# Stick-breaking attention: units in rising order of key blocks, and projections spread over pairs with a free unit between them

## The chip, the cores and the metric

The kernel runs on one core of a Trainium2 chip. The metric is device time in microseconds (us) of one execution of the whole layer; lower is better. PE is TensorE, DVE is VectorE, ACT is ScalarE, POOL is GpSimd, and SP is the queue that issues most DMAs.

## What is computed

A decoder layer on 1024 tokens of width 1024, in float32: RMSNorm, an input projection, eight heads of stick-breaking attention beside a pooling branch, an output projection, a top-4-of-32 mixture of experts, and a final RMSNorm. The change touches the attention alone, which is, cut to what matters (64 columns per head, query blocks of 128):

```python
z = einsum('bhqd,bhkd->bhqk', qi, kf) * scale
causal = key_pos[None, :] < q_pos[:, None]
log_1m_beta = where(causal, log_sigmoid(-z), 0.0)
shifted = pad(log_1m_beta[..., 1:], ((0, 0), (0, 0), (0, 0), (0, 1)))
tail = cumsum(shifted, axis=3, reverse=True)
weights = where(causal, exp(log_sigmoid(z) + tail), 0.0)
out = einsum('bhqk,bhkd->bhqd', weights, vf)
```

So a query block i needs the keys of blocks 0 to i, and its work grows with i + 1.

## The kernel before

The program runs in stages with a barrier between each two: project (norm, pooling, values), attend (the stage that is changed), project_out, route, experts, combine. Each engine has its own instruction list, in a written order, and semaphores tie the lists together.

In attend, heads are taken in four pairs (hp 0 to 3). A unit n is one query block i of one head; a pair has 16 units, two heads for each of eight query blocks, and p is a unit's place in its pair. The order of the blocks is the list ORDER in line 344. Every float32 product is made in three passes of a high and a low part (`three_passes`), so each operand has to be split: ACT copies the high part, and DVE or POOL subtracts it from the original.

Per unit n the engines do this:
- PE, in its iteration n: `scores(n + 2)` (three passes for each piece of up to 512 keys), then eight matmuls of a projection of q and k for a later pair, then `transposes(n)` (one per key block, in groups of up to four), `fold_values(n - 2)`, `values(n - 1)` (one matmul per key block).
- ACT, in its iteration n: `qk_high` when a projection has just ended, `split` of new weights when one is due, `half_copy(n - 2)`, `take(n - 3)`, `copies(n)` (the high part of the transposed weights), `sigmoids(n + 2)` (two per piece).
- POOL: two masks of 128 columns on what the sigmoids made (L513), and its share of the splits (L505).
- DVE, in its iteration n: `weights(n)` (a scan, L555, and a product, L558), `lows(n - 1)` (L543), `sum_parts(n - 2)` (L549), and `qk_low` (L529) after `qk_high`.

A projection is one of q (i = 0) or k (i = 1) for one half of the tokens, 24 matmuls of 512 columns into a PSUM bank. A pair has four (r % 4), each spread over three units by eight matmuls (L607), at p 0 to 11 without a pause, and all for the next pair. The four of pair 0 stand ahead of the first unit, each in its own bank. All later ones share the one bank `pj`, so that a new projection waits until the last one was read by `qk_low`:

```python
if r >= PROJ:
    pe.wait_ge(qk_lo_ok, r)
```

`qk_high` and `qk_low` of a projection run in iteration p = 3, 6, 9 or 12 of ACT and DVE, and the next projection begins in PE's iteration of the same number. In `scores` PE waits for all four projections of its pair: `pe.wait_ge(qk_lo_ok, PROJ * hp + PROJ)`. There are three score banks, two transpose banks (group q waits for `lows` of group q - 2), and two buffers of `stay`.

Of the kernel before, what the change touches and what calls it, by code (L numbers as in the profile page):

```python
# [16 lines left out]
F32 = mybir.dt.float32  # L17
# [4 lines left out]
ALU = mybir.AluOpType  # L22
# [6 lines left out]
KO = D // P  # L29
TT = T // P  # L30
# [310 lines left out]
def attend(nc, k, w_in, h_hi, h_lo, v_all, attn):  # L341

    PER_PAIR = 2 * TT
    ORDER = [4, 3, 5, 2, 6, 1, 7, 0]
    units = [(hp, i, h) for hp in range(PAIRS) for i in ORDER for h in range(2)]
    N = len(units)
# [6 lines left out]
    WT, BETA, SCORES, AHEAD = 4, 3, 3, 2  # L353
    PROJ = 4
    STEPS = 3 * KO
    PER_UNIT = 8
    UNITS_PER_PART = STEPS // PER_UNIT
    PROJ_UNITS = PROJ * UNITS_PER_PART
    assert PER_UNIT * UNITS_PER_PART == STEPS and PROJ_UNITS <= PER_PAIR - AHEAD
    SPLIT_AT = {7: (0, 0), 9: (0, 1), 13: (1, 0), 15: (1, 1)}  # L360
    half_k = lambda i, f: (slice(None), i, slice(f * KO // 2, (f + 1) * KO // 2))
    with ExitStack() as c:
# [25 lines left out]
        def pj_bank(r):  # L388
            return (pj, *sc)[r] if r < PROJ else pj

        with nc.Block() as block:

            @block.sync
            def _(sp):
                for hp in range(PAIRS):
                    for i in range(2):
                        if hp:
                            sp.wait_ge(wq_lo_ok[i], 2 * hp)
                        sp.dma_start(w_qk[:, i], w_in[0, :, i * QKV + hp * P:i * QKV + (hp + 1) * P]
                                     .rearrange("(k p) n -> p k n", p=P)).then_inc(w_qk_in[i], 16)  # L400

            @block.scalar
            def _(act):
                def split(hp, i, f):

                    if f == 0:
                        act.wait_ge(w_qk_in[i], 16 * hp + 16)
                        if hp:
                            act.wait_ge(pj_full, PROJ * (hp - 1) + 2 * i + 2)
                    part = half_k(i, f)  # L410
                    nc.scalar.activation(wq_hi[part], w_qk[part], ACT.Copy).then_inc(wq_hi_ok[i], 1)

                def qk_high(r):

                    hp, i, half = r // PROJ, r % PROJ // 2, r % 2
# [46 lines left out]
                for i in range(2):  # L462
                    for f in range(2):
                        split(0, i, f)
                v_high(0)
                for r in range(PROJ):
                    qk_high(r)
                    if r % 2:
                        for f in range(2):
                            split(1, r // 2, f)  # L470
                for n in range(AHEAD):
                    sigmoids(n)
                for n in range(N):
                    hp, p = divmod(n, PER_PAIR)
                    if hp + 1 < PAIRS:
                        if 0 < p <= PROJ_UNITS and p % UNITS_PER_PART == 0:
                            qk_high(PROJ * (hp + 1) + p // UNITS_PER_PART - 1)
                        if p == 5:
                            v_high(hp + 1)
                    if hp + 2 < PAIRS and p in SPLIT_AT:  # L480
                        split(hp + 2, *SPLIT_AT[p])
# [13 lines left out]
            @block.gpsimd  # L495
            def _(pool):
                for i in range(2):
                    last = nc.gpsimd.memset(stay[i][:, T:T + 1], 1.0)
                last.then_inc(one_ok, 1)

                def split(hp, i, f):

                    part = half_k(i, f)
                    pool.wait_ge(wq_hi_ok[i], 2 * hp + f + 1)
                    nc.gpsimd.tensor_tensor(wq_lo[part], w_qk[part], wq_hi[part].bitcast(F32), ALU.subtract).then_inc(wq_lo_ok[i], 1)  # L505

                for f in range(2):
                    split(0, 1, f)
                for n, (hp, i, _) in enumerate(units):
                    p = n % PER_PAIR  # L510
# [4 lines left out]
                    if n in (0, 1):  # L515
                        split(1, 1, n)
                    if hp + 2 < PAIRS and p in SPLIT_AT:
                        split(hp + 2, *SPLIT_AT[p])

            @block.vector  # L520
            def _(dve):
                nc.vector.tensor_tensor(fold[:], k["ident"][:, 0:HD], k["ident"][:, HD:P], ALU.add).then_inc(fold_ok, 1)

                def qk_low(r):

                    hp, i, half = r // PROJ, r % PROJ // 2, r % 2
# [33 lines left out]

                def first_split(hp):

                    for f in range(2):
                        part = half_k(0, f)
                        dve.wait_ge(wq_hi_ok[0], 2 * hp + f + 1)
                        nc.vector.tensor_tensor(wq_lo[part], w_qk[part], wq_hi[part].bitcast(F32), ALU.subtract).then_inc(wq_lo_ok[0], 1)

                first_split(0)
                dve.wait_ge(one_ok, 1)
                v_low(0)  # L570
                for r in range(PROJ):
                    qk_low(r)
                    if r == 1:
                        first_split(1)
                for n in range(N):
                    hp, p = divmod(n, PER_PAIR)
                    weights(n)
                    if n >= 1:
                        lows(n - 1)
                    if n >= 2:  # L580
                        sum_parts(n - 2)
                    if hp + 1 < PAIRS:
                        if 0 < p <= PROJ_UNITS and p % UNITS_PER_PART == 0:
                            qk_low(PROJ * (hp + 1) + p // UNITS_PER_PART - 1)
                        if p == 5:
                            v_low(hp + 1)
                lows(N - 1)
# [4 lines left out]
            def _(pe):  # L592
                pe.wait_ge(fold_ok, 1)

                def projection(r, steps):

                    hp, i, half = r // PROJ, r % PROJ // 2, r % 2
# [55 lines left out]

                for r in range(PROJ):
                    projection(r, range(STEPS))
                for n in range(AHEAD):
                    scores(n)
                for n in range(N):
                    hp, p = divmod(n, PER_PAIR)
                    if n + AHEAD < N:  # L660
                        scores(n + AHEAD)
                    if hp + 1 < PAIRS and p < PROJ_UNITS:
                        r, s = divmod(PER_UNIT * p, STEPS)
                        projection(PROJ * (hp + 1) + r, range(s, s + PER_UNIT))
                    transposes(n)
                    if n >= 2:
                        fold_values(n - 2)
                    if n:
                        values(n - 1)
# [934 lines left out]
```

## Time and profile before

| | |
|---|---|
| Median of three runs | 2335.42 us (2334.43 to 2335.97) |
| The profiled execution | 2338.23 us, its span 2336.5 us |
| PE busy | 2181.4 us, 93% of the span |
| DVE busy | 1702.1 us, 73% |
| ACT busy | 1412.2 us, 60% |
| POOL busy | 700.0 us, 30% |
| attend, from its first DVE instruction to its last ACT instruction | 128.11 to 477.38 us |
| its first scan | at 164.07 us |

The profiled execution is one run, 2.8 us above the median of the timed ones; 1.7 us of it lie outside the span. Times in the rows are counted from the span's start. The first scan ends what stands ahead of the first unit, so attend has about 36 us of preparation and 313 us of units.

### The profile page before, as it was taken

To read this page: it belongs to the slowest core of one execution; us is meant where nothing else is said; L and a number is where in the kernel's file an instruction comes from. 1 tells how busy PE (TensorE), PEld (TensorE's weight loads), DVE (VectorE), ACT (ScalarE), POOL (GpSimd) and SP (SyncE) were. 2 spreads that over 40 slices of the span, in tenths; PEclk is the share of its full clock that TensorE was granted. 3 is DMA by queue.
4 is the path that set the end of the run, shared out by engine and by line. 5 is a ranking of instruction groups with operands and counts; after the bars stand their busy time and mean duration, and the time that the engine had idled before them with its cause. 6 is when DMAs were issued, how large, how long until landed. Compare 5 with 4: busy or idle time off the path is not lost. (4 is left out here: it accounts for less than half of the span.)

```text
span 2336.5 us, 41223 instructions
## 1 busy us (share of the span) xinstructions
PE 2181.4 (93%) x14022; PEld 1887.3 (81%) x14023; DVE 1702.1 (73%) x1939; ACT 1412.2 (60%) x2035; POOL 700.0 (30%) x595
## 2 busy tenths in 40 slices
PE   7978888979689999999999999999999999999993
PEld 5756676758558899898998888999898998888992
DVE  4236756743457799887997777899887998777892
ACT  5134544531136687686876676877686776666872
POOL 0012211100013354343543333454343533333440
PEclk9989978579769999999999999999999999999997
DMA  4120000051268799988997788999898998777974
GB/s 140 37 63 10 10 1 1 1 200 44 93 238 265 240 307 299 290 267 266 307 296 240 244 247 275 288 323 300 277 281 261 304 304 277 239 245 245 285 224 165
DMA packets 373429, 490.45 MB, mean 210 GB/s; under 512 B 12288, under 2 KB 287232, under 8 KB 373344
## 3 DMA queue, kind: packets, MB, share of 16 engines
q1 hardware_dynamic: 359744, 442.94, 58.2%
q0 software_dynamic: 13632, 46.80, 7.7%
q8 instruction: 33, 0.54, 0.1%
q14 instruction: 20, 0.16, 0.0%
HBM read 452.75 MB, written 36.96 MB: 210 GB/s over the span
## 5 line engine op out<-in xcount | busy, mean ns | idle before, releaser
L1456 PE MATMUL mm<-x_s,w_hi 128*128 128x320 f32 (+1 forms) x4096 | 1023.6, 343 | 13.6 <-DVE pieces L1358 9.4
L1458 PE MATMUL mm<-x_s,w_lo 128*128 128x160 f32 (+1 forms) x4096 | 941.3, 230 | 0.0
L1456 PEld LDWEIGHTS mm<-x_s,w_hi 128*128 128x128 f32 x4096 | 772.6, 189 | 24.3 <-DVE pieces L1358 11.4
L1458 PEld LDWEIGHTS mm<-x_s,w_lo 128*128 128x128 f32 x4096 | 785.4, 192 | 1.2
L1316 DVE TENSOR_TENSOR w_lo<-raw,w_hi 128x2048 fp32r<-128x2048 f32 x192 | 439.6, 2289 | 119.3 <-ACT w_hi L1229 99.9
L1316 DVE TENSOR_TENSOR w_lo<-x,w_hi 128x2048 fp32r<-128x2048 f32 x192 | 439.0, 2294 | 119.4 <-ACT w_hi L1229 112.3
L1229 ACT ACTIVATE w_hi<-x 128x2048 fp32r<-128x2048 f32 x192 | 365.8, 1916 | 136.6 <-PE mm L1483 126.8
L1229 ACT ACTIVATE w_hi<-raw 128x2048 fp32r<-128x2048 f32 x192 | 367.3, 1913 | 7.9 <-PEq L893 7.5
L1194 POOL TENSOR_TENSOR pieces<-pieces 128x320 f32<-128x320 f32 x128 | 288.3, 2252 | 181.9 <-ACT pieces L1284 181.9
L1168 POOL DMA_INDIRECT acc_rows<-x,idx_cur x64 | 109.9, 1718 | 658.8 <-ACT x L1260 649.1
L1249 ACT ACTIVATE half<-mm,b_gu 128x160 f32<-128x160 f32 x512 | 185.9, 385 | 129.7 <-PE mm L1458 129.5
L1471 PE MATMUL dn<-w_hi,a_s 128*128 128x512 f32 x512 | 207.3, 405 | 0.0
L1472 PE MATMUL dn<-w_hi,a_s 128*128 128x512 f32 x512 | 203.0, 396 | 0.0
L1473 PE MATMUL dn<-w_lo,a_s 128*128 128x512 f32 x512 | 199.7, 390 | 0.0
L446 ACT ACTIVATE wT<-tp 128x512 fp32r<-128x512 f32 (+3 forms) x96 | 44.8, 496 | 153.6 <-PE tp L630 153.5
L1350 DVE TENSOR_TENSOR a_s<-pieces,a_s 128x320 fp32r<-128x320 f32 x128 | 122.3, 955 | 17.7 <-ACT a_s L1239 17.7
L1155 POOL DMA_INDIRECT rows<-h_rows,idx_next x64 | 104.6, 1634 | 74.1 <-DVE idx_next L1334 65.4
L1358 DVE TENSOR_TENSOR pieces<-mm,half 128x320 f32<-128x320 f32 x256 | 123.5, 482 | 4.5 <-ACT half L1249 4.5
L1239 ACT ACTIVATE a_s<-pieces 128x320 fp32r<-128x320 f32 x128 | 60.1, 470 | 97.0 <-DVE pieces L1345 97.0
L1473 PEld LDWEIGHTS dn<-w_lo,a_s 128*128 128x128 f32 x512 | 97.9, 191 | 22.5
L1471 PEld LDWEIGHTS dn<-w_hi,a_s 128*128 128x128 f32 x512 | 96.1, 188 | 23.1
L1472 PEld LDWEIGHTS dn<-w_hi,a_s 128*128 128x128 f32 x512 | 96.3, 188 | 18.0
(243 smaller groups left out, 3195.8 us busy)
## 6 DMA issues: line engine op xcount, KB each, us to landing
raw<-in_w_gate_up SPq DMA_DIRECT2D x160, 1024.0 KB, 6.0
x<-in_w_gate_up SPq DMA_DIRECT2D x96, 1024.0 KB, 7.1
x<-in_w_down SPq DMA_DIRECT2D x96, 1024.0 KB, 5.7
raw<-in_w_down SPq DMA_DIRECT2D x32, 1024.0 KB, 4.9
h_rows<-H SPq DMA_DIRECT2D x9, 512.0 KB, 2.6
acc_rows<-x POOLq DMA_DIRECT2D x9, 512.0 KB, 2.9
X<-in_x SPq DMA_DIRECT2D x8, 512.0 KB, 7.5
w_qk<-in_w_in SPq DMA_DIRECT2D x8, 512.0 KB, 4.2
```

The costliest lines, as they stand in the source:

```text
L1168: nc.gpsimd.indirect_dma_start(out=acc_rows, out_offset=bass.IndirectOffsetOnAxis(ap=idx_cur[0:SEG[s], s:s + 1], axis=0), in_=buf[:], in_o ...
L1194: nc.gpsimd.tensor_tensor(sig[j % 2], gate[j % 2], sig[j % 2], ALU.mult).then_inc(pre_ok, 1)
L1229: nc.scalar.activation(w_hi[c_ % SPLIT][:], raw[c_ % RAW][:], ACT.Copy).then_inc(hi_done, 1)
L1249: nc.scalar.activation(half[c_ % 2][:, m, :], mm[:, MC * (c_ % 2) + m, SLOTS:2 * SLOTS], ACT.Identity, bias=b_gu[:, col:col + 1]).then_inc ...
L1316: nc.vector.tensor_tensor(w_lo[c_ % SPLIT][:], raw[c_ % RAW][:], w_hi[c_ % SPLIT][:].bitcast(F32), ALU.subtract).then_inc(lo_done, 1)
L1350: nc.vector.tensor_tensor(a_s[:, MC * j:MC * j + MC, 1, :], glu[j % 2], a_s[:, MC * j:MC * j + MC, 0, :].bitcast(F32), ALU.subtract).then_ ...
L1358: nc.vector.tensor_tensor(dst[:], mm[:, q:q + MC, 0:SLOTS], half[c_ % 2][:], ALU.add).then_inc(sum_ok, 1)
L1456: nc.tensor.matmul(dst[:, :, 0:width], hi_[:, ko, m * P:(m + 1) * P], x_s[:, ko, :, 0:width], start=ko == 0, stop=False)
L1458: ins = nc.tensor.matmul(dst[:, 0, 0:width], lo_[:, ko, m * P:(m + 1) * P], x_s[:, ko, 0, 0:width], start=False, stop=ko == KO - 1)
L1471: nc.tensor.matmul(dn[n][:], high, hi_[:, ko % 4, :], start=ko == 0, stop=False)
L1472: nc.tensor.matmul(dn[n][:], low, hi_[:, ko % 4, :], start=False, stop=False)
L1473: ins = nc.tensor.matmul(dn[n][:], high, lo_[:, ko % 4, :], start=False, stop=ko == KO - 1)
```

## The change

Line 344 goes: query blocks now come as 0, 0, 1, 1, ... 7, 7. `scores` of blocks 0 to 3 wait for the first halves of q and k only, blocks 4 to 7 for all four.

A projection still takes three units of eight matmuls, and is followed by a unit without any. The four parts come in the order q first half, k first half, q second half, k second half. Those of pair hp start at its own p = -10, -6, -2 and 2: the first two wholly in the pair before, the third across the border (two units before it, one in it), the fourth inside the pair itself. Ahead of the first unit stand the first two projections of pair 0 and 16 of the 24 matmuls of the third, 64 matmuls in place of 96; the loop has 320 in place of 288, and the last 32 are in the last pair, at p = 0, 2, 3 and 4.

`qk_high` and `qk_low` of a projection run in the free unit (p = 1, 5, 9, 13), one iteration ahead of the next start. The values of the next pair are split at p = 11 in place of 5. The weights are split in quarters of 256 columns in place of halves of 512, one quarter a unit at p = 1 to 8, by ACT and POOL; DVE now makes only the four quarters of q of pair 0.

```diff
-    ORDER = [4, 3, 5, 2, 6, 1, 7, 0]
-    units = [(hp, i, h) for hp in range(PAIRS) for i in ORDER for h in range(2)]
+    units = [(hp, i, h) for hp in range(PAIRS) for i in range(TT) for h in range(2)]
...
-    SPLIT_AT = {7: (0, 0), 9: (0, 1), 13: (1, 0), 15: (1, 1)}
-    half_k = lambda i, f: (slice(None), i, slice(f * KO // 2, (f + 1) * KO // 2))
+    PARTS = [(0, 0), (1, 0), (0, 1), (1, 1)]
+    FIRST_UNIT = [6 - PER_PAIR, 10 - PER_PAIR, 14 - PER_PAIR, 2]
+    PROJ = len(PARTS)
+    start_of = {hp * PER_PAIR + FIRST_UNIT[r]: hp * PROJ + r for hp in range(PAIRS) for r in range(PROJ)}
+    SPLITS = 4
+    split_at = {hp * PER_PAIR + 1 + i * SPLITS + f: (hp + 1, i, f) for hp in range(PAIRS - 1) for i in range(2) for f in range(SPLITS)}
+    piece_k = lambda i, f: (slice(None), i, slice(f * KO // SPLITS, (f + 1) * KO // SPLITS))
...
-            return (pj, *sc)[r] if r < PROJ else pj
+            return sc[0] if r == 1 else pj
...
-                        if 0 < p <= PROJ_UNITS and p % UNITS_PER_PART == 0:
-                            qk_high(PROJ * (hp + 1) + p // UNITS_PER_PART - 1)
-                        if p == 5:
-                            v_high(hp + 1)
+                    if n - UNITS_PER_PART in start_of:
+                        qk_high(start_of[n - UNITS_PER_PART])
+                    if p == 11 and hp + 1 < PAIRS:
+                        v_high(hp + 1)
...
-                            pe.wait_ge(wq_lo_ok[i], 2 * hp + 2)
-                            if r >= PROJ:
-                                pe.wait_ge(qk_lo_ok, r)
+                            pe.wait_ge(wq_lo_ok[i], SPLITS * (hp + 1))
+                            if r >= 2:
+                                pe.wait_ge(qk_lo_ok, r if r > 2 else 1)
...
-                    pe.wait_ge(qk_lo_ok, PROJ * hp + PROJ)
+                    pe.wait_ge(qk_lo_ok, PROJ * hp + (2 if i < TT // 2 else PROJ))
...
-                for r in range(PROJ):
-                    projection(r, range(STEPS))
+                for n in range(-PER_PAIR, 0):
+                    for m in range(n - UNITS_PER_PART + 1, n + 1):
+                        if m in start_of:
+                            projection(start_of[m], range((n - m) * PER_UNIT, (n - m + 1) * PER_UNIT))
...
-                    if hp + 1 < PAIRS and p < PROJ_UNITS:
-                        r, s = divmod(PER_UNIT * p, STEPS)
-                        projection(PROJ * (hp + 1) + r, range(s, s + PER_UNIT))
+                    for m in range(n - UNITS_PER_PART + 1, n + 1):
+                        if m in start_of:
+                            projection(start_of[m], range((n - m) * PER_UNIT, (n - m + 1) * PER_UNIT))
```

## Rows read from the trace of the kernel before

**Rows 1.** Busy time of each engine in the four pairs; PEclk is the granted clock.
```profile
164.07:244.31 80.24, 68.28 (x341) 54.05 (x340) 55.11 (x75) 38.64 (x111) 23.32 (x39) 0.89 0.05 14
244.31:325.89 81.58, 69.92 (x338) 56.01 (x337) 53.51 (x77) 38.06 (x111) 17.43 (x37) 0.84 0.03 7
325.89:407.08 81.19, 70.85 (x343) 56.72 (x343) 53.44 (x77) 36.98 (x109) 11.71 (x33) 0.86 0.00 1
407.08:477.38 70.30, 63.07 (x251) 51.84 (x249) 50.41 (x76) 34.76 (x106) 10.68 (x30) 0.59 0.00 1
```

**Rows 2.** Who waited for whom in the units: us, times, longest.
```profile
DVE logits L549 <- ACT logits L454: 46.4, 42, 1.9
DVE wT L543 <- ACT wT L446: 45.0, 33, 4.4
PE pj L607 <- DVE k_lo L529: 10.0, 3, 3.5
PE pj L607 <- DVE q_lo L529: 7.5, 6, 1.6
```

**Rows 3.** Timeline of a projection's start at p = 9: start, duration.
```profile
211.81 0.77 PE L607 MATMUL pj<-h_hi,wq_hi 128*128 128x512 f32 x1 [3.53 <-DVE k_lo L529]
212.38 0.63 PE L607 MATMUL pj<-h_lo,wq_hi 128*128 128x512 f32 x1
212.80 0.63 PE L607 MATMUL pj<-h_hi,wq_lo 128*128 128x512 f32 x1
```

**Rows 4.** DVE's groups in the units by shape: busy us, mean ns.
```profile
L555 DVE TENSOR_TENSOR_SCAN stay<-stay 128x128 f32<-128x128 f32 x8 | 3.3, 413 | 0.0
L555 DVE TENSOR_TENSOR_SCAN stay<-stay 128x1024 f32<-128x1024 f32 x8 | 18.5, 2309 | 0.0
L558 DVE TENSOR_TENSOR beta<-beta,stay 128x128 f32<-128x128 f32 x8 | 2.3, 292 | 0.3
L558 DVE TENSOR_TENSOR beta<-beta,stay 128x896 f32<-128x896 f32 x8 | 8.7, 1092 | 0.3
L543 DVE TENSOR_TENSOR wT<-tp,wT 128x128 fp32r<-128x128 f32 x16 | 4.6, 284 | 3.6 <-ACT wT L446 3.6
L543 DVE TENSOR_TENSOR wT<-tp,wT 128x512 fp32r<-128x512 f32 x48 | 32.6, 687 | 26.4 <-ACT wT L446 26.4
L549 DVE TENSOR_TENSOR logits<-av,logits 128x128 f32<-128x128 f32 x64 | 18.5, 289 | 47.5 <-ACT logits L454 47.4
L529 DVE SCALAR_TENSOR_TENSOR q_lo<-pj,q_hi 128x512 fp32r<-128x512 f32 x6 | 4.1, 681 | 0.0
```

**Rows 5.** Timeline of PE in pair 1, at the full clock.
```profile
301.55 1.07 PE L644 MATMUL av<-wT,v_pair 128*128 128x256 f32 x7
...
304.48 0.39 PE L607 MATMUL pj<-h_hi,wq_lo 128*128 128x512 f32 x1
304.71 0.39 PE L607 MATMUL pj<-h_hi,wq_hi 128*128 128x512 f32 x1
...
308.08 1.09 PE L630 MATMUL tp<-ident,beta 128*128 128x128 f32 x8 [0.65 <-DVE beta L558]
```

**Rows 6.** Timeline of the stage's head and end.
```profile
148.15 0.39 PE L607 MATMUL sc<-h_hi,wq_hi 128*128 128x512 f32 x1
...
160.60 0.49 PE L112 MATMUL sc<-k_hi,q_hi 64*128 64x512 f32 x1 [1.41 <-DVE k_lo L529]
...
164.07 1.56 DVE L555 TENSOR_TENSOR_SCAN stay<-stay 128x640 f32<-128x640 f32 x1 [3.52 <-POOL stay L513]
164.26 2.44 POOL L505 TENSOR_TENSOR wq_lo<-w_qk,wq_hi 128x512 fp32r<-128x512 f32 x1
...
165.66 1.72 DVE L558 TENSOR_TENSOR beta<-beta,stay 128x640 f32<-128x640 f32 x1
...
471.81 0.41 DVE L555 TENSOR_TENSOR_SCAN stay<-stay 128x128 f32<-128x128 f32 x1
...
477.16 0.22 ACT L459 ACTIVATE attn<-av 128x64 f32<-128x64 f32 x1 [0.74 <-PE av L652]
```

**Rows 7.** ACT's sigmoid of a full piece: busy us, mean ns.
```profile
L437 ACT ACTIVATE beta<-sc 128x512 f32<-128x512 f32 x48 | 29.4, 613 | 0.0
```

More of the change, by code:

```diff
@@ L397, in _ @@
                         if hp:
-                            sp.wait_ge(wq_lo_ok[i], 2 * hp)
+                            sp.wait_ge(wq_lo_ok[i], SPLITS * hp)
                         sp.dma_start(w_qk[:, i], w_in[0, :, i * QKV + hp * P:i * QKV + (hp + 1) * P]
@@ L408, in split @@
                         if hp:
-                            act.wait_ge(pj_full, PROJ * (hp - 1) + 2 * i + 2)
-                    part = half_k(i, f)
+                            act.wait_ge(pj_full, PROJ * (hp - 1) + 2 + i + 1)
+                    part = piece_k(i, f)
                     nc.scalar.activation(wq_hi[part], w_qk[part], ACT.Copy).then_inc(wq_hi_ok[i], 1)
                 def qk_high(r):
-                    hp, i, half = r // PROJ, r % PROJ // 2, r % 2
+                    hp, (i, half) = r // PROJ, PARTS[r % PROJ]
                     act.wait_ge(pj_full, r + 1)
@@ L462, in _ @@
                 for i in range(2):
-                    for f in range(2):
+                    for f in range(SPLITS):
                         split(0, i, f)
                 v_high(0)
-                for r in range(PROJ):
+                for r in range(2):
                     qk_high(r)
-                    if r % 2:
-                        for f in range(2):
-                            split(1, r // 2, f)
                 for n in range(AHEAD):
@@ L474, in _ @@
                     hp, p = divmod(n, PER_PAIR)
-                    if hp + 1 < PAIRS:
-                        if 0 < p <= PROJ_UNITS and p % UNITS_PER_PART == 0:
-                            qk_high(PROJ * (hp + 1) + p // UNITS_PER_PART - 1)
-                        if p == 5:
-                            v_high(hp + 1)
-                    if hp + 2 < PAIRS and p in SPLIT_AT:
-                        split(hp + 2, *SPLIT_AT[p])
+                    if n - UNITS_PER_PART in start_of:
+                        qk_high(start_of[n - UNITS_PER_PART])
+                    if p == 11 and hp + 1 < PAIRS:
+                        v_high(hp + 1)
+                    if n in split_at:
+                        split(*split_at[n])
                     if n >= 2:
@@ L501, in split @@
                 def split(hp, i, f):
-                    part = half_k(i, f)
-                    pool.wait_ge(wq_hi_ok[i], 2 * hp + f + 1)
+                    part = piece_k(i, f)
+                    pool.wait_ge(wq_hi_ok[i], SPLITS * hp + f + 1)
                     nc.gpsimd.tensor_tensor(wq_lo[part], w_qk[part], wq_hi[part].bitcast(F32), ALU.subtract).then_inc(wq_lo_ok[i], 1)
-                for f in range(2):
+                for f in range(SPLITS):
                     split(0, 1, f)
                 for n, (hp, i, _) in enumerate(units):
-                    p = n % PER_PAIR
                     pool.wait_ge(sc_free, pieces_to[n])
@@ L514, in _ @@
                                                 pattern=[[-1, P]], channel_multiplier=1).then_inc(mask_ok, 1)
[L515 to L518, printed above, removed]
+                    if n in split_at:
+                        split(*split_at[n])
             @block.vector
@@ L524, in qk_low @@
                 def qk_low(r):
-                    hp, i, half = r // PROJ, r % PROJ // 2, r % 2
+                    hp, (i, half) = r // PROJ, PARTS[r % PROJ]
                     cols = slice(half * HALF, (half + 1) * HALF)
@@ L559, in weights @@
                                             ALU.mult).then_inc(weight_ok, 1)
[L561 to L568, printed above, removed]
+                for f in range(SPLITS):
+                    part = piece_k(0, f)
+                    dve.wait_ge(wq_hi_ok[0], f + 1)
+                    nc.vector.tensor_tensor(wq_lo[part], w_qk[part], wq_hi[part].bitcast(F32), ALU.subtract).then_inc(wq_lo_ok[0], 1)
                 dve.wait_ge(one_ok, 1)
                 v_low(0)
-                for r in range(PROJ):
+                for r in range(2):
                     qk_low(r)
-                    if r == 1:
-                        first_split(1)
                 for n in range(N):
@@ L581, in _ @@
                         sum_parts(n - 2)
[L582 to L586, printed above, removed]
+                    if n - UNITS_PER_PART in start_of:
+                        qk_low(start_of[n - UNITS_PER_PART])
+                    if p == 11 and hp + 1 < PAIRS:
+                        v_low(hp + 1)
                 lows(N - 1)
@@ L595, in projection @@
                 def projection(r, steps):
-                    hp, i, half = r // PROJ, r % PROJ // 2, r % 2
+                    hp, (i, half) = r // PROJ, PARTS[r % PROJ]
                     cols = slice(half * HALF, (half + 1) * HALF)
```

4 lines of the change are left out of this document (removed).

## The prediction

> **What bounds the kernel now.** I read first the table of stretches, cut at the first scan of each pair [rows 1]. Three pairs take 80 to 82 us, the last 70. PE counts as busy for 68 to 71 us of each, but its matmuls overlap in that count. Work it out instead from start-to-start distances at the full clock [rows 5]: 0.23 us for a 512-column pass (304.48 to 304.71), 0.11 us for a transpose (eight in 1.09 with a tail of 0.33), 0.12 us for a values matmul (seven in 1.07). A pair then needs 96 x 0.23 = 22 us for projections and about 34 us for the rest, 56 us. DVE is busy 53 to 55 us [rows 1]. Neither fills 81 us: the stage is bound by the handoffs between two nearly equal engines, in a written order.
>
> Next the table of waits [rows 2]. DVE waits 46 us for ACT's half copies and 45 us for its high parts. PE waits 17.5 us, nine times, for the `qk_low` of a projection that has just ended. The timeline shows why that wait is dear [rows 3]. At p = 3, 6 and 9 `qk_low` stands behind `weights(n)`, `lows` and `sum_parts` of the same iteration n in which PE wants to start the next projection, and `transposes(n)` stand behind that projection. At 211.81 PE had stood 3.53 us, and the passes then come at 0.42 us (212.38 to 212.80), not 0.23: the granted clock is at 1.2 GHz, not 2.4. So seven passes cost 1.4 us more.
>
> **A table of one step.** From the end of `weights(n)` to that of `weights(n+1)` I take the longer of two paths.
> PE: the longer of `transposes(n)` and (`lows(n-1)` + `sum_parts` + 0.1), then fold and values of n-1, `scores(n+3)`, and the projection part if the next unit has one.
> DVE: `lows(n-1)` + `sum_parts` + `qk_low` if due + `weights(n+1)`.
> Terms, with w = i + 1 key blocks: `weights` 0.30 + 0.404w, the line through 0.413 and 2.309 for the scan and 0.292 and 1.092 for the product; `lows` 0.28 to 0.69 for one group and the sum for two (1.37 at i = 7); `sum_parts` 0.29; `qk_low` 0.68 [rows 4]. PE: 0.11w transposes, 0.25 + 0.12w fold and values, and scores three passes a piece, by columns from the 0.23, at least 0.11 each (estimate): 0.33, 0.35, 0.52, 0.69, 1.02, 1.04, 1.21, 1.38; a part of a projection 8 x 0.23 = 1.85 [rows 5].
>
> First the old order, p = 0 to 15: 3.6, 5.1, 5.1, 4.4, 4.2, 5.5, 5.5, 4.0, 4.0, 5.95, 5.95, 4.2, 4.9, 4.0, 4.0, 3.6, in all 74.0. The nine waits add 17.5 / 3 = 5.8 a pair: 79.8. Measured are 80.2, 81.6, 81.2 from scan to scan [rows 1], 81.0 on average; the table is 1.5% short. For the last pair (15 steps, no projections) it gives 55.4 at the full clock and 71.0 with PE's terms doubled. Measured: the last scan starts at 471.81 [rows 6], so 64.7 from the pair's first; less 1.7 for the longer first product and scan, 63 lie about halfway, with a granted clock of 0.59 [rows 1].
>
> **The change, part by part.**
>
> *Free unit.* `qk_low` now runs one iteration ahead of the start that needs it, and PE's fold, values and scores between them (at least 0.37 + 0.33) cover its 0.68 us. The 17.5 us of waits and the half-clock passes behind them go. If the cover is gone, 0.3 us at each of 13 starts, 4 us.
>
> *Rising order, new places.* The table for one new pair: 3.3, 3.4, 3.4, 3.8, 2.2, 4.4, 4.4, 4.7, 3.3, 5.3, 5.3, 5.75, 4.5, 5.7, 5.1, 5.2, in all 69.8, against 79.8. Four of the ten microseconds are the order, since large `lows` now meet large PE work less often beside small units. Most large steps are at 5.1 to 5.7 on both engines, with little slack in either, and `transposes` of a two-group unit wait for `lows(n-1)` more often in a row. So I add 3.2 a pair, three times the old table's miss: 73, and 3 x 73 = 219. Bounds: 69.8 and the old 80.7 from the end of the first weights (167.4) to the last pair's.
>
> *Last pair.* It has four units with projection parts. Steps 1 to 4 take 14.0; the eleven behind them 42.2 at the full clock and 54.4 with PE doubled. PE has more gaps here than anywhere, so I take a value nearer the slow end, 66, bounds 56 and 68.
>
> *Head.* PE's second projection ends at 148.15, where the third starts [rows 6]. Sixteen passes of it, 3.6 us, bring `scores(0)` to 151.8, in place of 160.60. The third reuses `pj`, but `qk_low(0)` ran during the second, so no wait. `scores` of one block, two sigmoids of 128 columns and a mask take about 1.4 us; the first scan starts at 153.2 in place of 164.07, and the first weights end at 153.9. Before they ended at 165.66 + 1.72 = 167.4: 13.5 us.
>
> *End.* The last unit is now i = 7. Before, 472.6 (last weights) to 477.4 (last copy) [rows 6] took 4.8. Now `lows` 0.69, transposes 0.9, two copies 1.2, `lows` 0.69, values 0.5 and the same closing handoffs: 6.2.
>
> *Quarters.* On ACT and POOL 24 quarters in the loop replace 12 and 10 halves, with the same elements. Beside one half (2.44 us from 164.26) a product of 640 columns took 1.72 us [rows 6], where the line gives 0.83, so POOL's splits cost DVE up to 0.9 each. They move to p = 1 to 8, where DVE's path is 1 to 2 us under PE's in six of the eight steps. I count nothing; uncovered, 24 x 0.45 = 11 us, half a half each. The Trainium skill, in "SBUF — State Buffer", section "Who interferes with whom", says that a DVE instruction with two SBUF inputs and a GpSimd one that reads SBUF exclude each other for whole instructions; by that rule the block is one quarter's length, and the sum would be worse by those 11 us only if DVE were the bound there.
>
> *DMAs* of w_qk are eight as before, asked for once `wq_lo` is done, 12 units ahead of use: nothing. `v_high` and `v_low` at p = 11 are in the table.
>
> **The sum.** 153.9 + 219 + 66 + 6.2 = 445.1, against 477.4: 32.3 us. The profiled execution took 2338.2; so 2305.9 by it, and 2303 by the median of 2335.4. Later stages stand behind a barrier and keep their time.
>
> **Rivals.**
>
> *The order gives nothing back.* Large units now follow each other, and a longer loop binds: `transposes(n)`, ACT's two copies (1.2), four sigmoids (4 x 0.6) [rows 7], `qk_high` 0.64, half copy 0.3, `sum_parts`, `weights(n+2)` 3.5, `lows` 0.7, about 10 us for two units, 5.0 each. For it: DVE already waits 46 us for half copies [rows 2]. Against: 5.0 is just under the 5.1 to 5.75 of the table. If the pairs stay at 80.7 and the last takes 68, the end is 153.9 + 242 + 68 + 6 = 470: 7 us saved, 2328.
>
> *PE's clock falls at each free unit (the other side).* Each of 12 free units lets PE idle; if the granted clock drops there, the next eight passes cost 8 x 0.2 = 1.6 us more and the other matmuls of two units about 2.4, 4 us in all, 48 us: 2303 + 48 = 2351, slower. It decides from 32 / 12 = 2.7 us a free unit. For it: the passes at 0.42 after a stall of 3.53 [rows 3]. Against: free units leave PE idle for about 1 us in the table (4.5 against 3.85), and the pairs that have such stalls were still granted 0.84 to 0.89 [rows 1]. The Trainium skill, in "TensorE: Matmul & The Clock Gate", section "A second HAM failure mode: psum-queue depth-cycling", has PE idling briefly but often between groups as enough to swing the clock; by that rule this rival is the outcome.
>
> *Splits hold the masks (slower too).* POOL's quarter at unit n waits for ACT's quarter of iteration n, and the mask of n + 1 is queued behind it, though its sigmoids are done: 0.4 + 0.6 to 1.2 us, plus 0.64 at p = 1 and 5. Everything behind that mask is DVE's `weights(n+1)`, then `transposes(n+1)`. To eat 32 us, 24 units must each lose 1.35 us. Against: small units have `weights` of 0.7 to 1.9 in steps of 3.3 to 4.4. At 1.6 each, none of it covered: 24 x 1.6 = 38 us, 2303 + 38 = 2341.
>
> *It does not do what it says* is excluded: the places of all 13 later starts follow from the list.
>
> **Numbers.** Forecast, 2288 to 2318: 0.60. Order gives nothing, 2318 to 2331: 0.20. Splits hold the masks or a mix that ends near the old time: 0.11. Clock falls: 0.09. The low end is the table without my additions, last pair at 62: 153.9 + 209.5 + 62 + 5 = 430, 47 us, 2288. The high end is the first rival's 2328. A measurement of this kernel tells about 0.2%, 4.7 us. Faster by more: 0.60 and most of the second case, 0.77. Within: 0.09. Slower: 0.14.
>
> **What would show it.** First scan near 153, and PE's waits for `q_lo` and `k_lo` under 3 us. Pairs of 70 to 76 us from scan to scan at a clock of at least 0.85; the last at 0.6 to 0.7. Scan starts of i = 7 some 5.1 to 5.8 apart, with POOL's masks never late there. I am wrong if the pairs stay at 80, which the wait of DVE for half copies would then show above 46 us; if the clock in the pairs is under 0.75; or if DVE waits for POOL's masks by more than 10 us in all at p = 2 to 9.

## The result: faster, by more than the range allowed

The changed kernel takes 2285.24 us (median of four runs, 2278.47 to 2286.13) against 2335.69 us for the kernel before (four runs). The ratio is 0.9778, interval 0.9759 to 0.9798: 50 us saved, where 32 were forecast, and the time lies 3 us below the predicted range. The profiled execution took 2286.13 us, its span is 2284.4 us.

The stretches of the changed kernel, cut at the first scan of each pair (row one is the head); columns as in [rows 1], which they answer to:

```profile
127.50:152.57 25.07, 18.59 (x76) 14.99 (x77) 4.36 (x8) 6.88 (x16) 4.25 (x8) 0.80 0.32 84
152.57:219.12 66.55, 63.30 (x315) 47.65 (x314) 51.70 (x73) 36.77 (x108) 18.88 (x41) 0.95 0.06 16
219.12:287.82 68.70, 65.60 (x346) 50.37 (x345) 53.38 (x78) 39.14 (x117) 18.15 (x40) 0.98 0.06 16
287.82:356.48 68.66, 65.53 (x346) 50.33 (x346) 53.39 (x79) 39.14 (x117) 18.13 (x40) 0.98 0.00 1
356.48:426.20 69.72, 63.28 (x301) 51.77 (x300) 52.75 (x79) 36.69 (x110) 9.15 (x30) 0.78 0.00 1
```

Three pairs went from 80.2, 81.6, 81.2 us to 66.6, 68.7, 68.7, with DVE's busy time nearly unchanged (53 to 55 us before, 52 to 53 now) and the granted clock up: it was 0.84 to 0.89 and is now 0.95 to 0.98. PE's records of the three pairs hold 14.6 us less busy time and 24.5 us less idle time. The last pair, to the end of the stage, is as long as before (69.7 against 70.3). Then the waits of its units, which answer to [rows 2] (us, times, longest):

```profile
DVE logits L543 <- ACT logits L455: 34.4, 37, 1.8
DVE wT L537 <- ACT wT L447: 15.8, 15, 2.8
DVE stay L549 <- POOL stay L509: 11.7, 14, 3.7
```

DVE's wait for ACT's high parts fell from 45.0 to 15.8 us, and the one for half copies from 46.4 to 34.4. PE's waits for `q_lo` and `k_lo` (17.5 us) are gone but for 0.37 us at the first part of pair 0's last projection. That start, and one behind a free unit, which answers to [rows 3]:

```profile
156.40 0.47 PE L594 MATMUL pj<-h_hi,wq_hi 128*128 128x512 f32 x1 [0.37 <-DVE q_lo L523]
...
191.87 0.50 PE L594 MATMUL pj<-h_hi,wq_hi 128*128 128x512 f32 x1
192.20 0.39 PE L594 MATMUL pj<-h_lo,wq_hi 128*128 128x512 f32 x1
192.43 0.39 PE L594 MATMUL pj<-h_hi,wq_lo 128*128 128x512 f32 x1
```

The second start has no wait in front, and the passes come at 0.23 us, the full clock, where [rows 3] had 0.42. DVE's groups by shape (busy us, mean ns) are those of [rows 4] within a few per cent, so nothing was gained inside an instruction:

```profile
L549 DVE TENSOR_TENSOR_SCAN stay<-stay 128x1024 f32<-128x1024 f32 x8 | 18.3, 2286 | 0.0
L552 DVE TENSOR_TENSOR beta<-beta,stay 128x896 f32<-128x896 f32 x8 | 8.7, 1093 | 0.3
L537 DVE TENSOR_TENSOR wT<-tp,wT 128x512 fp32r<-128x512 f32 x48 | 32.2, 684 | 6.8 <-ACT wT L447 6.7
```

Head and end of the stage, which answer to [rows 6]:

```profile
151.07 0.33 PE L112 MATMUL sc<-k_hi,q_hi 64*128 64x128 f32 x2
...
152.57 0.49 DVE L549 TENSOR_TENSOR_SCAN stay<-stay 128x128 f32<-128x128 f32 x1 [3.70 <-POOL stay L509]
...
416.19 2.28 DVE L549 TENSOR_TENSOR_SCAN stay<-stay 128x1024 f32<-128x1024 f32 x1
...
426.20 0.22 ACT L460 ACTIVATE attn<-av 128x64 f32<-128x64 f32 x1 [0.84 <-PE av L639]
```

The last copy ends at 426.4 in place of 477.4: 51.0 of the 52.1 us between the two spans. Everything behind it takes the same (1858 and 1859 us).

**What hangs on a wait of PE.** A stretch of the kernel before in pair 1 shows what follows the longest of the nine waits. Timeline around the start of the projection at p = 9 (start, us, what; in brackets the idle time before it):

```profile
287.90 1.09 DVE L558 TENSOR_TENSOR beta<-beta,stay 128x896 f32<-128x896 f32 x1
...
290.17 0.68 DVE L529 SCALAR_TENSOR_TENSOR k_lo<-pj,k_hi 128x512 fp32r<-128x512 f32 x1
...
291.00 0.77 PE L607 MATMUL pj<-h_hi,wq_hi 128*128 128x512 f32 x1 [3.55 <-DVE k_lo L529]
...
294.55 1.70 PE L630 MATMUL tp<-ident,beta 128*128 128x128 f32 x7
295.64 1.13 ACT L446 ACTIVATE wT<-tp 128x512 fp32r<-128x512 f32 x2 [6.80 <-PE tp L630]
...
296.27 1.16 DVE L543 TENSOR_TENSOR wT<-tp,wT 128x512 fp32r<-128x512 f32 x2 [4.36 <-ACT wT L446]
```

Read it as a ring. DVE finishes the weights of unit 9 at 289.0, and only then, with two more instructions between, `qk_low`; PE has stood 3.55 us for it; the part of the projection runs 3.5 us at half the clock; the transposes of unit 9, whose data lay ready since 289.0, start at 294.55; ACT copies; and DVE, which had only one small unit left to do, has stood 4.36 us for that copy. One wait makes PE idle first and DVE idle next. The two idle times are one delay seen from two engines, so they do not add up. Behind the three waits for `k_lo` (2.9 to 3.6 us) DVE stood 3.8 to 4.4 us in this way, behind those at p = 6 (0.9 us) 1.7 us.

### The profile page after: what moved, and what is told of

Read it like the earlier page. It is cut to its first block and busy times, and to the rows that moved or that the text cites. A ratio compares the mean times of both kernels' runs of the same rounds, so it can differ in the third digit from the quotient of the medians.

```text
span 2284.4 us, 41255 instructions
## 1 busy us (share of the span) xinstructions
PE 2156.4 (94%) x14022; PEld 1860.4 (81%) x14023; DVE 1695.1 (74%) x1939; ACT 1411.9 (62%) x2051; POOL 703.4 (31%) x611
## 5 line engine op out<-in xcount | busy, mean ns | idle before, releaser
L1183 POOL TENSOR_TENSOR pieces<-pieces 128x320 f32<-128x320 f32 x128 | 275.0, 2149 | 180.2 <-ACT pieces L1273 180.2
L1339 DVE TENSOR_TENSOR a_s<-pieces,a_s 128x320 fp32r<-128x320 f32 x128 | 117.5, 918 | 17.7 <-ACT a_s L1228 17.7
L1144 POOL DMA_INDIRECT rows<-h_rows,idx_next x64 | 104.6, 1634 | 67.6 <-DVE idx_next L1323 58.8
```

The lines of the kernel that those rows point to most:

```text
L1183: nc.gpsimd.tensor_tensor(sig[j % 2], gate[j % 2], sig[j % 2], ALU.mult).then_inc(pre_ok, 1)
L1339: nc.vector.tensor_tensor(a_s[:, MC * j:MC * j + MC, 1, :], glu[j % 2], a_s[:, MC * j:MC * j + MC, 0, :].bitcast(F32), ALU.subtract).then_ ...
```

## The experiments

First scan, the three pairs from scan to scan, the last pair from its first to its last scan, and the start of the stage's last copy, all from one profiled execution each. A ratio is that of the mean times, to the kernel before run beside. Behind its last scan the old order has 5 to 7 us to the last copy and the rising order 10 to 12, since its last unit is the largest, so the column of the last pair compares only kernels of one order.

| kernel | median us | ratio (interval) | first scan | pairs | last pair | last copy |
|---|---|---|---|---|---|---|
| before | 2335.7 | 1 | 164.1 | 80.2, 81.6, 81.2 | 64.7 | 477.2 |
| changed | 2285.2 | 0.9778 (0.9759 to 0.9798) | 152.6 | 66.6, 68.7, 68.7 | 59.7 | 426.2 |
| order alone | 2313.4 | 0.9908 (0.9881 to 0.9935) | 161.9 | 77.0, 82.9, 77.9 | 44.4 | 456.4 |
| free unit alone | 2290.6 | 0.981 (0.9783 to 0.9837) | 162.8 | 69.6, 68.4, 63.1 | 62.1 | 431.2 |
| changed, no free unit | 2311.3 | 0.9905 (0.9873 to 0.9936) | 153.8 | 80.4, 76.4, 78.2 | 52.0 | 452.1 |
| changed, whole head | 2294.5 | 0.982 (0.9791 to 0.9849) | 162.8 | 65.2, 67.1, 70.2 | 59.9 | 435.1 |
| changed, halves | 2277.5 | 0.9753 (0.973 to 0.9777) | 151.2 | 65.8, 70.2, 67.6 | 58.5 | 423.1 |
| changed, four extra | 2281.6 | 0.9762 (0.9743 to 0.9782) | 152.9 | 66.6, 68.7, 68.7 | 57.3 | 424.1 |
| changed, two extra | 2280.3 | 0.9763 (0.9744 to 0.9783) | 152.3 | 63.5, 70.1, 68.8 | 53.0 | 417.6 |
| changed again | 2285.7 | 0.9781 (0.9759 to 0.9803) | 152.2 | 66.5, 68.7, 68.8 | 59.8 | 425.9 |
| before, extra matmuls | 2322.3 | 0.9949 (0.9932 to 0.9967) | 163.1 | 81.0, 81.6, 76.8 | 55.8 | 463.7 |
| before, `qk_low` first | 2334.9 | 1.0002 (0.9985 to 1.002) | 163.6 | 83.5, 82.1, 79.6 | 60.3 | 476.5 |
| changed, halves, two extra | 2279.1 | 0.9753 (0.9721 to 0.9785) | 152.2 | 64.2, 70.7, 70.2 | 53.0 | 421.8 |
| free unit, two extra | 2286.7 | 0.9784 (0.975 to 0.9817) | 162.7 | 69.3, 68.4, 63.2 | 62.9 | 431.8 |

### The order alone

```diff
-    ORDER = [4, 3, 5, 2, 6, 1, 7, 0]
+    ORDER = list(range(TT))
```

> The kernel before with nothing but the rising order (projections still at p = 0 to 11 without a free unit, all four of pair 0 ahead). By the table of steps: 73.5 us a pair where the old order gave 74.0, and the three waits of a pair for qk_low stay, so pairs of about 80 us from scan to scan; first weights some 4.5 us earlier because the first units are small; last pair 4 us shorter; end 1.4 us longer: about 9 us saved in all, ratio 0.996, granted clock in the pairs still under 0.90, PE's waits for q_lo and k_lo still 15 us or more. Rival, that the order itself is what saves the time: pairs of 74 us or less and over 20 us saved.

Measured: 22 to 24 us saved; the total is the rival's, the pairs are not. The waits stayed (11.1 and 5.8 us for `q_lo` and `k_lo`), and the pairs are 237.7 us together where they were 243.0: 5 us. The head gave 2 us, and the longer end took 7 back. The rest, 20 us, is the last pair, which the forecast had put at 4. Its stretches with the pair before (pairs 2 and 3, columns as in [rows 1]):

```profile
321.70:399.59 77.89, 67.77 (x345) 52.92 (x345) 53.13 (x77) 37.34 (x109) 10.70 (x33) 0.93 0.00 1
399.59:443.95 44.36, 38.95 (x226) 28.78 (x226) 42.69 (x69) 32.41 (x98) 8.26 (x30) 1.00 0.00 1
```

At a granted clock of 1.00 the last pair is bound by DVE (42.7 busy of 44.4 us); before, at 0.59 [rows 1], it was 64.7. So the same order that saves little in the loaded pairs was worth 20 us where PE has little to do and kept its clock. The changed kernel did not get these 20 us: its last pair ran at 0.78. That is one reason why the order alone (22 us) and the free unit alone (45 us) add up to more than the whole change.

### The free unit alone

```diff
+    STEPS_AT = {0: (0, 0, 8), 1: (0, 8, 16), 2: (0, 16, 24), 4: (1, 0, 8), 5: (1, 8, 16), 6: (1, 16, 24),
+                8: (2, 0, 12), 9: (2, 12, 24), 11: (3, 0, 12), 12: (3, 12, 24)}
+    READ_AT = {3: 0, 7: 1, 10: 2, 13: 3}
...
```

> The kernel before in its old order, all four projections still for the next pair, but with a free unit behind each: parts of 8, 8, 8 at p = 0 to 2 and 4 to 6, of 12 and 12 at p = 8, 9 and 11, 12; qk_high and qk_low at p = 3, 7, 10 and 13. By the table of steps 70.1 us a pair against 74.0 + 5.8 before: pairs of 71 to 72 us, 25 to 29 us saved in all, ratio 0.988 to 0.989, granted clock above 0.93 in the pairs, PE's waits for q_lo and k_lo under 3 us. Rival, that only the nine waits themselves come back: 17.5 us saved and pairs of 75 us. Second rival, that free units without the rising order change nothing: pairs of 80 us.

Measured: 46 us, nine tenths of the whole change, with the old order, the old head and the old splits. The direction of the table held, its size did not: pairs of 69.6, 68.4 and 63.1. PE's waits for `q_lo` and `k_lo` do not appear at all. Both rivals fall.

```profile
162.82:232.39 69.57, 66.64 (x341) 52.58 (x341) 53.80 (x74) 38.58 (x111) 25.03 (x39) 0.93 0.06 16
232.39:300.78 68.39, 65.46 (x345) 51.79 (x344) 52.46 (x77) 38.80 (x115) 18.40 (x37) 0.95 0.03 9
300.78:363.83 63.05, 60.73 (x339) 48.45 (x337) 51.81 (x77) 35.64 (x107) 13.86 (x33) 1.00 0.00 1
```

The three rows are the three pairs. The third has a granted clock of 1.00 and is 5.6 us shorter than its counterpart in the changed kernel (68.7 at 0.98). That one also makes eight quarters of a split, and this one none, so the 5.6 us are not the order's alone; but over all three pairs (201.0 against 203.9) no gain of the rising order shows beside a free unit.

These rows and [rows 1] also say what the three pairs got back. They are 42.0 us shorter. PE's records show 25.8 us less idle time in them, 17.5 of it the waits for `q_lo` and `k_lo`, and 16.2 us less busy time for the same matmuls, at a clock of 0.93 to 1.00 in place of 0.84 to 0.89. So nine waits of 2 us went together with 42 us of pair time, but only part of that is waiting: a good third is the same matmuls at a higher clock. Whether the clock rose because the waits went, no run here separates.

### The changed kernel without free units

```diff
-    FIRST_UNIT = [6 - PER_PAIR, 10 - PER_PAIR, 14 - PER_PAIR, 2]
+    FIRST_UNIT = [7 - PER_PAIR, 10 - PER_PAIR, 13 - PER_PAIR, 0]
```

> The changed kernel with its order, quarters and spread projections, but the free units gathered into one stretch: a projection starts at p = 7, 10, 13 and 0 directly behind the last, so qk_low runs in the same iteration as the next start again. If the waits for qk_low are what the free units remove: PE waits 15 to 25 us for q_lo and k_lo, the granted clock falls under 0.92 in the pairs, pairs of 74 to 77 us instead of 68.7, 15 to 25 us slower than the changed kernel, ratio to the kernel before 0.985 to 0.99. Rival, that the rising order and the spread alone carry the gain: pairs within 1 us of 68.7, ratio 0.978.

Measured: 26 us slower than the changed kernel, just above what was expected, and the pairs longer than expected (80.4, 76.4, 78.2). PE waits 9.6 and 5.1 us again, 14.7 together, and DVE's wait for ACT's high parts is back from 15.8 to 32.6:

```profile
DVE wT L537 <- ACT wT L447: 32.6, 24, 3.8
...
PE pj L594 <- DVE q_lo L523: 9.6, 7, 2.1
...
PE pj L594 <- DVE k_lo L523: 5.1, 3, 1.7
```

The last pair is 52.0 here, at a clock of 1.00, 8 us shorter than in the changed kernel, so spreading the free units is worth about 31 us in the pairs. More of that is clock than waiting. The three pairs:

```profile
153.77:234.19 80.42, 73.48 (x311) 56.60 (x312) 51.92 (x73) 37.00 (x108) 17.32 (x41) 0.79 0.05 14
234.19:310.55 76.36, 70.77 (x349) 55.19 (x347) 53.79 (x79) 39.25 (x117) 15.69 (x40) 0.89 0.05 15
310.55:388.75 78.20, 71.83 (x347) 56.59 (x346) 53.87 (x78) 39.24 (x117) 15.69 (x40) 0.87 0.00 1
```

Against the changed kernel PE has 21.7 us more busy time in them and 9.4 us more idle time. The clock is at 0.50 in the steps from unit 5 to 8 of each pair, in and behind the four units in a row without a part (p = 3 to 6). So this run shows that free units in one stretch do not serve, but not that the waits for `qk_low` alone cost the 31 us.

### The whole head

```diff
+    start_of = {(n if m >= PROJ else n - 6): m for n, m in start_of.items()}
...
-                for r in range(2):
+                for r in range(PROJ):
                     qk_high(r)
```

> The changed kernel with all four projections of pair 0 ahead of the first unit again (and its units at p = 0, 2, 3, 4 of pair 0 without parts). By the table of steps: first scan 8 to 9 us later than 152.6, near 161, and pair 0 shorter by 7 us (66.6 to about 60), so only some 2 us slower than the changed kernel, ratio to the kernel before 0.979. Rival, that DVE and not PE bounds the small units: pair 0 stays at 66 and all 8 to 9 us are lost, ratio 0.982.

Measured: 9 us slower; the rival's number. The first scan came 10.2 us later than in the changed kernel (162.8, 152.6), and pair 0 gave back only 1.4. But DVE does not bound the small units. The steps from unit 0 to 7, here and in the changed kernel:

```profile
162.80:180.57 17.77, 14.99 (x50) 10.81 (x50) 12.43 (x26) 9.89 (x33) 8.58 (x21) 0.58 0.11 30
```
```profile
152.57:172.56 19.99, 18.55 (x83) 13.34 (x82) 14.20 (x27) 10.76 (x35) 9.44 (x21) 0.93 0.10 27
```

DVE is busy for 12.4 of 17.8 us. PE has 33 records less to run and took only 3.6 us less for them, at a clock of 0.58 in place of 0.93. The step from unit 7 to 8 then took 8.2 us (7.4 in the changed kernel).

### Splits in halves

```diff
-    SPLITS = 4
+    SPLITS = 2
...
-split_at = {hp * PER_PAIR + 1 + i * SPLITS + f:
+split_at = {hp * PER_PAIR + 1 + i * 4 + 2 * f:
```

> The changed kernel with the weights split in halves of 512 columns, one every second unit (p = 1, 3, 5, 7), in place of quarters at p = 1 to 8: the same elements in half as many instructions. If the splits lie in cover, as the prediction counted them: within 2 us of the changed kernel. Rival, that a longer POOL split holds the mask behind it and DVE's product with it: 24 quarters become 12 halves that each cost up to 0.9 us more, 5 to 11 us slower, and DVE waits for POOL's masks clearly more than the 11.7 us of the changed kernel.

Measured: 2277.5 against 2285.7 us beside it, 8 us faster in the medians, with intervals that overlap. The profiled stage ended 2.9 us earlier; the rest of that execution's 7.4 us lies behind the stage, where nothing differs. DVE's wait for masks did rise, from 11.7 to 14.8 us, as the rival had it (3.7 us of each lie ahead of the first scan), but the time did not: the rival (halves slower) is wrong. How much the quarters cost against halves stays open, 3 us by the profiled stage, up to 8 by the medians. What either costs against no split at all, no run shows.

### Extra matmuls in the last pair, four or two a unit

```diff
+                    if n >= N - PER_PAIR + 6:
+                        if n == N - PER_PAIR + 6:
+                            pe.wait_ge(qk_lo_ok, PROJ * PAIRS)
+                        for _ in range(FILL):
+                            nc.tensor.matmul(pj[:], wq_hi[:, 0, 0, :], h_hi[:, 0, 0:HALF], start=True, stop=True)
                     transposes(n)
```

> The changed kernel with four extra 512-column matmuls (into the free projection bank, never read) in each unit of the last pair from its p = 6 on: 40 matmuls, 9 us at the full clock. If the last pair is long because the granted clock falls to half behind its last projection part (59.7 us from first to last scan at a clock of 0.69 in its later part, where the kernel with the order alone took 44.4 at 1.00): the clock stays at 1.00, that stretch falls to 46 to 50 us, 10 to 14 us saved in all, ratio to the kernel before about 0.973. Rival, that PE's own work bounds these units: the extra matmuls add 9 us at the full clock and up to 17 at half, ratio 0.982 or more.

> As the run with four extra matmuls a unit, with two. If it is the granted clock that matters and two are enough to keep it, as good as four or 1 to 3 us better; if two are too few, the clock in the last pair's later part is near 0.7 and the time that of the changed kernel or up to 5 us more.

> The changed kernel itself once more, on the same chip as the three beside it, as their yardstick: ratio 0.978, the first scan at 152.6, pairs of 66.6, 68.7, 68.7 and 59.7 us from first to last scan of the last.

The later part of the last pair, from the scan of its p = 6 to its last scan: the changed kernel run beside, then with two extra, then with four.

```profile
376.17:415.93 39.76, 36.50 (x153) 30.21 (x153) 33.54 (x44) 22.76 (x66) 5.78 (x18) 0.65 0.00 1
```
```profile
374.67:407.70 33.03, 30.52 (x172) 22.66 (x172) 32.44 (x44) 22.76 (x66) 5.65 (x18) 1.00 0.00 1
```
```profile
376.86:414.15 37.29, 36.05 (x191) 27.39 (x191) 33.38 (x43) 22.77 (x66) 5.61 (x18) 0.95 0.00 1
```

More work on PE made the stretch 6.7 us shorter with two extra matmuls a unit: the clock went from 0.65 to 1.00 and DVE became busy for 32.4 of 33.0 us. Four a unit brought the clock up too (0.95), but took 4.3 us longer than two; the 20 matmuls more are 4.6 us at 0.23 us each. The gains of the whole kernel, 5.4 and 4.0 us, are at the edge of what these runs tell (the intervals overlap); the stretch itself is clear. The first expectation, 10 to 14 us, was too high. Part of the scatter between executions is the clock too: with the same instructions, pair 0 took 63.5 us with two extra and 66.5 without, all of it in one step (4.3 and 7.3 us from unit 7 to 8).

### The kernel before, with extra matmuls where no projection runs

```diff
+                    if hp + 1 == PAIRS or p > PROJ_UNITS:
+                        pe.wait_ge(qk_lo_ok, PROJ * min(hp + 2, PAIRS))
+                        for _ in range(2):
+                            nc.tensor.matmul(pj[:], wq_hi[:, 0, 0, :], h_hi[:, 0, 0:HALF], start=True, stop=True)
```

> The kernel before, order and projections as they were, with two extra 512-column matmuls (into the projection bank, never read) in each unit that has no projection part: p = 13 to 15 of the first three pairs and the whole last pair. Nothing of the waits for qk_low is touched. If the granted clock is a separate part of the time: the last pair falls from 64.7 us (clock 0.59) to about 50 (clock near 1), the other pairs by 1 to 3 us, 17 to 23 us saved, ratio 0.991. Rival, that the low clock is only a mark of the waits: the extra matmuls bring nothing, ratio 1.000 to 1.005.

Measured: 13 us saved by the medians, less than the 17 to 23 expected. The waits for `qk_low` are the same to a tenth (10.0 and 7.5 us), the last pair fell from 64.7 to 55.8 with a clock of 0.91, and two of three loaded pairs did not move. So in the last pair the clock is a part of the time by itself, and extra matmuls hold it up in the old order too. For the loaded pairs this run tells little: in the two that kept their time the clock hardly moved (0.89 and 0.87, where it was 0.89 and 0.84), and in the third, 4.4 us shorter, it rose from 0.86 to 0.91.

### `qk_low` ahead of the weights, no free unit

```diff
+                    if hp + 1 < PAIRS and 0 < p <= PROJ_UNITS and p % UNITS_PER_PART == 0:
+                        qk_low(PROJ * (hp + 1) + p // UNITS_PER_PART - 1)
                     weights(n)
```

> The kernel before with one call moved: DVE runs qk_low ahead of weights(n) in iteration n and not behind weights(n), lows(n-1) and sum_parts(n-2). No free unit, old order, same places on PE. If the queue ahead of qk_low is what PE waits for, and each wait costs more than its own length: PE waits under 5 us for q_lo and k_lo, pairs of 69 to 72 us, 25 to 40 us saved, ratio 0.983 to 0.989. Rival, that the pause itself (a unit without a projection part) is what helps: pairs of 77 to 80 us and at most 10 us saved.

Measured: nothing, 1.0002. PE's waits did fall, from 17.5 to 9.6 us, but DVE now stands for ACT's copy of the projection, ahead of weights that lay ready (waits of this kernel: us, times, longest):

```profile
DVE k_lo L529 <- ACT k_hi L417: 30.7, 8, 5.0
PE tp L629 <- DVE beta L558: 21.4, 5, 6.2
DVE q_lo L529 <- ACT q_hi L417: 21.1, 6, 5.1
...
PE pj L606 <- DVE q_lo L529: 5.2, 6, 1.2
PE pj L606 <- DVE k_lo L529: 4.4, 3, 1.5
```

About 8 of these 52 us are the last two projections ahead of the first unit, as before; the rest is new, and PE now waits for late weights. Turning the queue round moves the wait from one engine to the other, and the rival's numbers came nearer (pairs of 83.5, 82.1 and 79.6). What helps is time between the end of a projection and the next start, which is what the free unit is.

### The two best edits together, and the old order with extra matmuls

The first is the changed kernel with `SPLITS = 2` and two extra matmuls; the second is the free unit alone with two extra matmuls in each unit of the last pair.

> The changed kernel with two extra matmuls a unit at the end of the last pair and with splits in halves, each of which came out faster alone (2280.3 and 2277.5 us beside 2285.7). If they add up, as their places suggest (the first pairs and the last): 2272 to 2274 us, ratio 0.973. If the halves gained only by chance of the clock, as for two extra matmuls alone: 2280, ratio 0.976.

> The old order with free units (2290.6 us) and two extra matmuls in each unit of the last pair. If that pair is long by the clock (62.1 us at 0.65): it falls to 48 to 52 us, 10 to 13 us saved, 2278 to 2280 us, level with or better than the changed kernel. Rival: the extra matmuls cost as much as the clock brings, 2290.

Measured: 2279.1, so the gains do not add up, though this and the three like it are all some 4 to 8 us under the changed kernel. And 2286.7 for the second, 4 us under the free unit alone with overlapping intervals; its last pair stayed at 62.9 us, its clock at 0.76. It is not the old order that defeats the extra matmuls: the kernel before with the same two in every unit of the last pair had 55.8 us at 0.91. Why there and not here stays open.

## Why the prediction was wrong

**The step that failed** is the sum of the loaded pairs: "So I add 3.2 a pair", 73 each and 219 in all. They took 66.6, 68.7 and 68.7, 203.9 us together: 15.1 us of the 18.7 by which the stage ended earlier than summed (426.4 against 445.1). The table without the addition gave 69.8 a pair, 1.1 above two of the three. The reason given, that large units side by side leave no slack, is answered by the scan starts: the eight steps from unit 8 to 16 of the second pair took 4.7, 5.3, 3.7, 6.0, 4.2, 5.7, 4.8 and 4.8 us, 39.1 together where the table had 40.1 (3.3, 5.3, 5.3, 5.75, 4.5, 5.7, 5.1, 5.2). There was nothing to add.

A second term was put at nothing: the low clock. The prediction names passes at half the clock behind a wait and leaves them out of the sum; the table has every pass at 0.23 us. The old pairs, at 0.84 to 0.89, still came out 1.5% from it. That was luck, two errors that cancel: at a clock of 1.00 the free unit alone had a pair of 63.1 us where the table has 70.1. The old kernel was no test of the table's parts, and its small miss no reason for an addition.

**The range** took the table's end at 2288 and stopped there, 3 us above the result. (Its other end is 2318 in one sentence and 2328 in another; neither matters here.) It took the table for a floor, and it is none: each step of it assumes that PE starts the transposes just when DVE ends the weights. Where PE is the later one, `lows` and `sum_parts` can be done by then and fall out of PE's path. PE was mostly the later one: in the loaded pairs of the changed kernel its transposes waited for the weights in 4 of 48 units. That this alone makes the table too long is argued, not shown.

**How much belongs to what** was off too, though the sum hid it. I booked 5.8 us a pair for the waits and 4.2 for the order. The runs give nearly all to the free unit: 46 us alone, 26 lost when the free units are gathered. The order alone saves 5 us in the pairs, and beside the free unit none is seen. What the prediction named, half-clock passes and transposes behind the projection, was right in kind; that the pairs got back 16 us of PE's busy time by the clock it did not count.

**Point by point.** Head: first scan at 152.6, forecast 153.2. PE's waits: 0.4 us, forecast under 3. Clock in the pairs 0.95 to 0.98, forecast at least 0.85. Scan starts of i = 7: 4.8 us apart, forecast 5.1 to 5.8. Last pair: 62.4 us from the end of the first weights to that of the last, forecast 66; the time lay again about halfway between the two ends of the table (56.2 and 68.4), its clock of 0.78 above the 0.6 to 0.7 forecast. End: 6.7 us, forecast 6.2. Quarters at nothing: tested only against halves, which were not slower. DVE's waits for masks in the units are 8.0 us (the other 3.7 of the 11.7 lie ahead of the first scan), under the 10 us named as a sign of being wrong: 12 waits of 0.6 us at p = 4, 5, 8 and 9, where a quarter stands ahead of the mask, and one of 0.7 at p = 2.

**The rivals.** "The order gives nothing back" was half true for the order and false for the time, as the free unit carried it. "PE's clock falls at each free unit" did not happen at each, but it did at one in four: in all three loaded pairs the clock is at 1.00 but for the steps behind the free unit at p = 5, where it is 0.54 to 0.85 (last section). The step from unit 7 to 8 took 7.4, 6.0 and 5.9 us there, and 4.3 us in pair 0 of the run with two extra matmuls, where the clock stayed at 1.00 with the same instructions: 6 us in three pairs by this step, not the 48 of the rival. The Trainium skill, in "TensorE: Matmul & The Clock Gate", section "A second HAM failure mode: psum-queue depth-cycling", speaks of short frequent idling as enough to swing the clock; this trace agrees at p = 5, where PE idles 1.01 us just before the fall, and does not agree at p = 14, where it idles 0.98 to 1.01 us and the clock stays at 1.00. In the last pair the clock falls at about 378 us, again behind the free unit at p = 5, and stays low. That parts stop there is not enough to explain it: with the order alone, and without free units, the last pair has no parts either from p = 3 on, and a clock of 1.00. "Splits hold the masks" is seen, at 0.6 us each time, 7.3 us in all; what it costs is not shown.

## What to carry to other kernels

When two engines alternate over one buffer in fixed queues, look at what stands behind the waiting instruction: with nine waits of 2 us gone the pairs were 42 us shorter, 17.5 of it the waits, 8 other idle time of PE, and 16 the same matmuls at a higher granted clock. Put slack between producer and consumer (one unit without a part) rather than turn the order within a queue. And when a table of steps agrees within 2% with the old kernel, that is no proof of its parts, as errors can cancel: check it against a kernel that differs in one part, here the free unit alone, before adding to it or taking it for a floor.

## What the runs showed of the hardware

In the loaded pairs of the changed kernel the granted clock fell at one place, behind the free unit at p = 5. PE in pair 0:

```profile
169.07 0.43 PE L639 MATMUL av<-fold,logits 128*128 128x64 f32 x2 [1.01 <-DVE logits L543]
...
172.55 0.63 PE L594 MATMUL pj<-h_lo,wq_hi 128*128 128x512 f32 x1
172.97 0.63 PE L594 MATMUL pj<-h_hi,wq_lo 128*128 128x512 f32 x1
```

It idled 1.01 us in the free unit, and the passes of the next part come at 0.42 us, where they came at 0.23 before. Pair 1, the steps from unit 5 to 6, 6 to 7, 7 to 8 and 8 to 9:

```profile
235.28:239.80 4.52, 3.50 (x21) 2.55 (x20) 3.02 (x6) 3.35 (x10) 1.22 (x4) 1.00 0.40 118
239.80:242.74 2.94, 2.94 (x13) 2.35 (x12) 2.90 (x5) 1.14 (x5) 2.02 (x4) 0.79 0.03 6
242.74:248.69 5.95, 5.75 (x25) 4.33 (x25) 2.89 (x6) 2.50 (x8) 1.03 (x3) 0.82 0.00 0
248.69:253.36 4.67, 4.59 (x25) 3.44 (x24) 3.27 (x4) 2.50 (x8) 1.21 (x4) 1.00 0.00 0
```

It does not fall there in every execution: with the same instructions it stayed at 1.00 in pair 0 of the run with two extra matmuls. What decides it, no run here shows.

In the last pair the clock stayed down for 24 us while PE was busy by the records. Four stretches of 4 us in the last pair of the changed kernel (PE busy is the first number behind the length, the granted clock the one behind POOL):

```profile
372.00:376.00 4.00, 3.31 (x19) 2.27 (x17) 1.87 (x5) 2.48 (x8) 0.54 (x2) 1.00 0.00 0
...
380.00:384.00 4.00, 4.00 (x16) 3.36 (x15) 3.73 (x6) 1.98 (x8) 0.54 (x2) 0.50 0.02 4
...
400.00:404.00 4.00, 4.00 (x14) 3.04 (x14) 2.80 (x4) 1.41 (x6) 0.54 (x2) 0.50 0.00 0
...
408.00:412.00 4.00, 3.98 (x27) 3.01 (x25) 3.97 (x6) 3.57 (x9) 0.54 (x2) 1.00 0.00 0
```

It fell to 1.2 GHz after 376, behind the last part and a free unit, and stayed there to 404 though PE shows no idle time from 380 on: 14 to 17 instructions in 4 us, where it is 27 at 2.4 GHz. Then it came back, with PE no busier than before. Two matmuls of 512 columns more in each unit kept it at 1.00. In these rows the busy time of PE does not tell its clock.
